# Filler turns, smaller first loads and paired compression groups in a two-block transformer kernel

## The edit

The memory tokens' first load of 512 columns becomes two of 256 columns, the second of them behind the first weights. The first half granule of weights is loaded, rounded, subtracted and multiplied in two quarters of its own. TensorE turns the identity into an unused bank six times after the gains and eight times between the second and the third block of tokens. The compression runs two groups behind every second granule, and its later loads are issued by twos.

```diff
@@ Gemm / Stage, first granule only
+                if b == 0:
+                    act.wait_ge(e.s_opening.sem, e.s_opening.at(1))
+                    e.nc.scalar.activation(e.WH[0][:, 0:n // 4], e.RAW[0][:, 0:n // 4], ACT.Copy).then_inc(e.s_openhi.sem, 1)
+                    act.wait_ge(e.s_opening_next.sem, e.s_opening_next.at(1))
+                    e.nc.scalar.activation(e.WH[0][:, n // 4:n // 2], e.RAW[0][:, n // 4:n // 2], ACT.Copy).then_inc(self.hi.sem, 1)
+                    continue
...
+            if self.opening(j) and b == 0:
+                for k, ready, done in ((0, (e.s_openhi.sem, e.s_openhi.at(1)), e.s_openlo), (1, (self.hi.sem, self.hi.at(1)), self.lo)):
+                    part = slice(k * n // 4, (k + 1) * n // 4)
+                    dve.wait_ge(*ready)
+                    e.nc.vector.tensor_tensor(e.WL[0][:, part], e.RAW[0][:, part], e.WH[0][:, part].bitcast(F32), ALU.subtract).then_inc(done.sem, 1)
+                continue
...
-                sp.dma_start(dst[:, 0:2], self.view(c, q)[:, 0:2]).then_inc(e.s_opening.sem, 16)
+                for k, part in enumerate((e.s_opening, e.s_opening_next)):
+                    sp.dma_start(dst[:, k:k + 1], self.view(c, q)[:, k:k + 1]).then_inc(part.sem, 16)
+                self.prev.second(sp)
                 sp.dma_start(dst[:, 2:4], self.view(c, q)[:, 2:4]).then_inc(e.s_load[0].sem, 16)
...
@@ First
         if j == 0:
             sp.dma_start(e.CT[:, 0:P], i["consts"][:, 0:P]).then_inc(e.s_ident.sem, 16)
-        if j < 4:
+            sp.dma_start(e.PR[:, :, 0:2 * P], i["mem"][0].rearrange("(m p) d -> p m d", p=P)[:, :, 0:2 * P]).then_inc(e.s_early.sem, 16)
+        if 0 < j < 4:
...
+    def second(self, sp):
+        sp.dma_start(e.PR[:, :, 2 * P:CHUNK], e.i["mem"][0].rearrange("(m p) d -> p m d", p=P)[:, :, 2 * P:CHUNK]).then_inc(e.s_mem[0].sem, 16)
...
         e.nc.tensor.transpose(e.PS[:, 3, 0:16], e.ROWS[0:16, 0, :], e.CT[0:16, 0:16]).then_inc(e.s_gturned.sem, 1)
+        self.busy(0)
+
+    IDLE = 6, 8
+
+    def busy(self, part):
+        e = self.e
+        for _ in range(self.IDLE[part]):
+            e.nc.tensor.transpose(e.PS[:, 2, 0:P], e.CT[:, 0:P], e.CT[:, 0:P])
...
@@ Turn.turn
         for k in range(4 * q, 4 * q + 4):
+            if k == 2 and self.early is not None:
+                self.first.busy(1)
             self.ready(pe, k)
...
@@ Even.sync
-        i = s if s < 4 else s - self.COMPRESS - 2
-        if 0 <= i < 2 * self.GROUPS and (s < 4 or i >= 4):
+        two = s - self.COMPRESS - 4
+        for i in (s,) if s < 4 else (two, two + 1) if 4 <= two < 2 * self.GROUPS and two % 2 == 0 else ():
...
@@ Even.tensor
-        i = s - self.COMPRESS
-        if 0 <= i < 2 * self.GROUPS:
+        two = s - self.COMPRESS
+        for i in (two - 1, two) if 0 < two < 2 * self.GROUPS and two % 2 else ():
```

More of the change, by code:

```diff
@@ L336, in build @@
         e.s_opening = Signal(ctx, nc, "s_opening", 16)
+        e.s_early = Signal(ctx, nc, "s_early", 16)
+        e.s_opening_next = Signal(ctx, nc, "s_opening_next", 16)
+        e.s_openhi = Signal(ctx, nc, "s_openhi")
+        e.s_openlo = Signal(ctx, nc, "s_openlo")
         e.s_part = Signal(ctx, nc, "s_part")
@@ L352, in build @@
         flow.add(First)
-        flow.add(Gemm, evac="kv", prep=Norm(e, e.PR[:, :, 0:D], GC_MEM, loaded=e.s_mem, lead=STREAM), beside=Constants(e))
+        flow.add(Gemm, evac="kv", prep=Norm(e, e.PR[:, :, 0:D], GC_MEM, loaded=e.s_mem, lead=STREAM, early=e.s_early), beside=Constants(e))
         even = Even(e)
@@ L516, in split_hi @@
                 self.prep.turn_hi(act, 0, (b,))
-                part = (e.s_opening, self.load[0])[b]
-                act.wait_ge(part.sem, part.at(1))
+                if b == 0:
[4 more added lines that the diff above has]
+                    continue
+                act.wait_ge(self.load[0].sem, self.load[0].at(1))
             free = self.used.at(j * 2 + b - HL + 1)
@@ L703, in tensor @@
                     pe.wait_ge(prep.alo.sem, prep.alo.at(2 * q + b + 1))
-                pe.wait_ge(self.lo.sem, self.lo.at(2 * j + b + 1))
+                opening = self.opening(j) and b == 0
+                if not opening:
+                    pe.wait_ge(self.lo.sem, self.lo.at(2 * j + b + 1))
                 wh, wl = (x[(2 * j + b) % HL][:, 0:2 * w].rearrange("p (k n) -> p k n", n=w) for x in (e.WH, e.WL))
@@ L707, in tensor @@
                     kk = q * 4 + b * 2 + k
+                    if opening:
+                        part = (e.s_openlo, self.lo)[k]
+                        pe.wait_ge(part.sem, part.at(1))
                     for m in range(MT):
@@ L904 @@
 class Turn:
-    gain = None
+    gain, early = None, None
     def __init__(self, e, tile, lead=None):
@@ L917, in follow @@
     def follow(self, prev):
+        if self.early is not None:
+            self.first = prev
         if self.lead is not None and self.final is None:
@@ L1020, with __init__ @@
 class Norm(Turn):
-    def __init__(self, e, src, gain, loaded=None, lead=None):
+    def __init__(self, e, src, gain, loaded=None, lead=None, early=None):
         super().__init__(e, lambda k, m: src[:, m, k * P:(k + 1) * P], lead)
@@ L1027, in __init__ @@
             self.final = [(part.sem, part.at(1)) for part in loaded]
+        self.early = early
         self.src, self.gain = src, gain
@@ L1032, in ready @@
     def ready(self, pe, k):
-        if k % 4 == 0:
+        if self.early is not None and k == 0:
+            pe.wait_ge(self.early.sem, self.early.at(1))
+        elif k % 4 == (0 if self.early is None or k > 3 else 2):
             pe.wait_ge(*self.final[k // 4])
@@ L1039, in after_hi @@
         if q == 2:
+            if self.early is not None:
+                act.wait_ge(self.early.sem, self.early.at(1))
             for part in self.final:
```

## What the kernel has to compute

```python
mem_n = rms_norm(mem, mem_norm_gain)                    # mem: 256 x 2048
kv = jnp.einsum('bmd,dc->bmc', mem_n, w_kv)             # 2048 x 1024, for each of 2 layers
...
h = rms_norm(x, norm_gain[0])
proj = jnp.einsum('bsd,dc->bsc', h, even_w_in[0])
...
def compress(t, pe, w1, w2):                            # for keys and for values
    blk = t[:, cmp_gather] + pe[:, None, :]             # windows of 32 tokens, stride 16
    blk = blk.transpose(0, 1, 3, 2, 4).reshape(B, n_cmp, G, NSA_CMP_LEN * Dh)
    hid = jax.nn.silu(jnp.einsum('bcgf,fh->bcgh', blk, w1))   # w1: 4096 x 256
    return jnp.einsum('bcgh,hd->bcgd', hid, w2)
```

## Where the time went without the edit

| | before |
|---|---|
| time, median of 3 runs | 3047.24 us (3045.77 to 3049.77) |
| the profiled execution: time, span | 3047.33 us, 3045.5 us |
| TensorE products busy | 3028.7 us, 99% |
| TensorE weight loads busy | 2530.5 us, 83% |
| VectorE, ScalarE busy | 1723.0 us, 1546.8 us |
| TensorE waits for data in 0 to 420 us | identity 2.9 us, tokens 3.2 us, low half of weights 2.4 us |
| DMA | 551.84 MB, mean 181 GB/s |

### One profiled run, no edit

The page is one execution under the profiler, slowest core; times in us unless marked ns, Lnnn a source line. Parts: engine busy times, 40 slices in busy tenths (PEclk is TensorE's granted clock), DMA queues, the critical chain, the costliest instruction groups (busy, mean ns, idle before and its releaser), DMA issues.

```text
span 3045.5 us, 37391 instructions
## 1 busy us (share of the span) xinstructions
PE 3028.7 (99%) x14291; PEld 2530.5 (83%) x14291; DVE 1723.0 (57%) x2010; ACT 1546.8 (51%) x2124; POOL 290.5 (10%) x212
## 2 busy tenths in 40 slices
PE   8999999999999999999999999999999999999999
PEld 7888888988888888888888888888888888888887
DVE  5556655589555685544444555568855444444555
ACT  5546555555554664543444444467845434444443
POOL 1042200145000340000000000001000000000000
PEclk9999999999999999999999999999999999999999
DMA  8664435555445544556555555565455556555554
GB/s 297 217 214 154 132 129 173 161 184 176 143 161 180 182 150 139 181 185 200 185 187 182 196 193 193 187 208 174 142 196 180 193 179 194 191 179 194 193 194 150
DMA packets 256433, 551.84 MB, mean 181 GB/s; under 512 B 9696, under 2 KB 42720, under 8 KB 245568
## 3 DMA queue, kind: packets, MB, share of 16 engines
q1 hardware_dynamic: 255536, 548.79, 54.4%
q0 software_dynamic: 752, 1.48, 0.2%
q10 hardware_dynamic: 32, 0.01, 0.0%
HBM read 548.14 MB, written 2.10 MB: 181 GB/s over the span
## 4 chain that ended last, share of the span: by engine, by line
PE 61%; issue 1%; ACT 1%; POOL 0%; DVE 0%; DVEq 0%
PE psum L2305 31%; PE psum L2443 16%; PE psum L711 11%; PE psum L2581 2%; PE psum L2274 1%; PE psum L2032 0%; PE psum L934 0%; POOL proj L1218 0%; PE psum L1404 0%; POOL rotation_temps L1218 0%; ACT weights_hi L522 0%; DVE weights_lo L534 0%; PE psum L2564 0%; POOL proj L1241 0%; ACT rnn_decay L2618 0%
## 5 line engine op out<-in xcount | busy, mean ns | idle before, releaser
L534 DVE TENSOR_TENSOR weights_lo<-weights,weights_hi 128x1024 fp32r<-128x1024 f32 (+2 forms) x1016 | 1271.4, 1262 | 1015.4 <-ACT weights_hi L522 1013.8
L522 ACT ACTIVATE weights_hi<-weights 128x1024 fp32r<-128x1024 f32 (+2 forms) x1016 | 1053.5, 1047 | 1205.3 <-PE psum L711 564.5
L711 PE MATMUL psum<-weights_hi,act_hi 128*128 128x512 f32 (+3 forms) x1952 | 765.7, 392 | 4.0 <-DVE weights_lo L534 3.8
L711 PE MATMUL psum<-weights_hi,act_lo 128*128 128x512 f32 (+3 forms) x1952 | 750.3, 384 | 0.0
L711 PE MATMUL psum<-weights_lo,act_hi 128*128 128x512 f32 (+3 forms) x1952 | 749.5, 384 | 0.0
L2305 PE MATMUL psum<-weights_hi,act_hi 128*128 128x512 f32 x1408 | 549.8, 390 | 0.0
L2305 PE MATMUL psum<-weights_hi,act_lo 128*128 128x512 f32 x1408 | 548.1, 389 | 0.0
L2305 PE MATMUL psum<-weights_lo,act_hi 128*128 128x512 f32 x1408 | 547.8, 389 | 0.0
L711 PEld LDWEIGHTS psum<-weights_hi,act_hi 128*128 128x128 f32 x1952 | 367.5, 188 | 75.9 <-issue 10.6
L711 PEld LDWEIGHTS psum<-weights_hi,act_lo 128*128 128x128 f32 x1952 | 367.4, 188 | 68.2
L711 PEld LDWEIGHTS psum<-weights_lo,act_hi 128*128 128x128 f32 x1952 | 367.9, 188 | 63.0
(11 more groups left out here) (257 smaller groups left out, 1899.4 us busy)
## 6 DMA issues: line engine op xcount, KB each, us to landing
weights<-in_ffn_w_gate SPq DMA_DIRECT2D x88, 1024.0 KB, 5.2
weights<-in_ffn_w_up SPq DMA_DIRECT2D x88, 1024.0 KB, 5.1
weights<-in_ffn_w_down SPq DMA_DIRECT2D x88, 1024.0 KB, 4.8
weights<-in_odd_w_in SPq DMA_DIRECT2D x40, 1024.0 KB, 5.1
weights<-in_even_w_in SPq DMA_DIRECT2D x36, 1024.0 KB, 5.1
weights<-in_w_out SPq DMA_DIRECT2D x32, 1024.0 KB, 5.0
weights<-in_rnn_w_in SPq DMA_DIRECT2D x32, 1024.0 KB, 5.4
weights<-in_attn_w_qkv SPq DMA_DIRECT2D x24, 1024.0 KB, 5.2
```

What stands on the lines that cost most here:

```text
L522: e.nc.scalar.activation(e.WH[(2 * slot + b) % HL][:, 0:n // 2], e.RAW[slot][:, b * n // 2:(b + 1) * n // 2], ACT.Copy).then_inc(self.hi.s ...
L534: e.nc.vector.tensor_tensor(e.WL[s][:, 0:n // 2], e.RAW[slot][:, b * n // 2:(b + 1) * n // 2], e.WH[s][:, 0:n // 2].bitcast(F32), ALU.subt ...
L711: last = e.nc.tensor.matmul(e.PS[:, banks.start + m, 0:w], a, x, start=(kk == 0 and n == 0), stop=(kk == KT - 1 and n == 2))
```

## Measured

Change in run time: -0.22%.

| | before | changed |
|---|---|---|
| median of 9 runs | 3047.31 us (3045.77 to 3049.77) | 3040.80 us (3039.13 to 3042.66) |
| ratio, 95% interval | | 0.9978 (0.9970 to 0.9987) |
| the profiled execution: time, span | 3047.33 us, 3045.5 us | 3040.86 us, 3039.2 us |

The kernel became 6.5 us faster, 0.21%. The sum of the prediction, 4.8 us, was 1.7 us too small; the time lies inside the range, and just beyond the 0.2% within which the likeliest case was put.

The account below looks back on a forecast made before the run. TensorE, busy for 99% of the span, was taken as the bound. Start of the products 1.5, clock 1.7 and compression 1.6 sum to 4.8 us, so 3047.24 becomes 3042.4 us; range 3039.8 to 3045.6.

Parts of the forecast that it names:

- the likeliest case: Whole kernel: the time stays within 0.2% of the kernel before; chance 0.75.
- the opening and the compression add up: Whole kernel: TensorE is busy 99% of the span, so an opening ended sooner ends the kernel sooner; gains sum to 4.8 us.
- An earlier first product: Opening: smaller first token loads and quarter weight splits start the products sooner, near 9.0 in place of 10.77; gain 1.5 us.
- Full speed from the first product: Opening: fourteen filler turns keep TensorE busy, so the first twelve products take nearer 2.7 than 4.6 us; gain 1.7 us.
- Compression by twos: Compression: pairing the 16 groups removes eight passages at 0.2 us each, the products stay; gain 1.6 us.
- The way to slower: Late tokens, weights and paired loads: TensorE waits about 1 us per six late pairs; with cold clock near 3050 us; slower 0.03.
- the case that had 0.22: Whole kernel: faster by over 0.2%; chance 0.22.

## Looking back

### Why the prediction was right, and what it mis-sized

**That the opening and the compression add up, and nothing gives them back: right.** The forecast took TensorE as the bound, so that each microsecond saved there ends the kernel sooner; it has no wait for data between the opening and 420 us. In the traces the changed kernel is 3.73 us ahead of the kernel before when the compression starts, 6.39 behind it and 6.3 at the end of the span. With the changes of the opening alone (smaller loads and splits, and fillers) the lead was 3.98 us ahead of the compression and 3.97 behind it; with the groups paired and nothing else the compression became 2.66 us shorter, as with both. The times agree, but less sharply: the opening alone took 3043.94 us and the pairs alone 3044.51, against 3046.79 before, gains of 2.9 and 2.3, with intervals of about 3 us to either side; with both it was 3040.80 against 3047.31, 6.5.

**An earlier first product, forecast at 1.5 us: right in mechanism, 1.99 measured.** It moved from 10.77 to 8.78. The first turn came at 4.99 and not at 5.3, and the second half of the tokens was turned by 8.8 and not by 9.3. With the filler turns taken out, and nothing else, the first product is already at 8.94, so nearly all of it is due to the smaller first loads and splits.

**Full speed from the first product, forecast at 1.7 us: right in the profiled execution, 1.78 measured.** The filler turns, whose result nobody reads, were to bring TensorE to full speed before its first product. The first twelve products take 2.81 us in place of 4.59. With the fillers taken out the kernel took 3042.92 us and the twelve 4.93 us, so that they ended at 13.87: the smaller loads alone bring that end only 1.5 us forward, because more of the earlier products run at half speed. The sum counts on this gain, but it doesn't come each time: of five profiled executions with fillers four had full speed at the first product, and one, with gaps of 0.50 and 0.79 us between its turns, came to it only at 12.55, and its twelve ended at 13.78, as without fillers. The Trainium skill, in "TensorE: Matmul & The Clock Gate", Part 1: The HAM clock gate, says that activity releases the engine from 1.2 to 2.4 GHz and that the point at which it does so varies between runs, by half a microsecond either way. Steps of 0.43 and 0.23 us for 512 columns are these two levels, and the traces agree that the point varies, but by far more: with the same six and eight fillers it came between 6.3 us (the opening alone) and 12.55.

**Compression by twos, forecast at 8 x 0.2 = 1.6 us: the step that was mis-sized; 2.66 measured.** The forecast put 0.2 us on each of the eight passages from full-width products to a group of the compression and back that the pairing removes. This is 1.1 of the 1.7 us by which the sum fell short. The rows before held the larger number. A group alone made the way between its two neighbours 0.88 us long in place of 0.23, and stretched the step behind it from 0.23 to 0.34; that is 0.76 us for a group. In a pair the second group costs 0.44. The difference, 0.32, is in the main what TensorE pays for going from products over 128 columns of its array to products over 32 and back. A turn of the identity, of full width, put between the two groups of each of six pairs made each of them 0.39 us longer, though a turn costs 0.11 and no number format changes there; eight such turns between full-width products cost 0.11 each and nothing more. The forecast had 0.25 us per group of idle weight loads in hand and rounded it down, although the exit has a cost of its own: the weight load behind a group starts 0.41 us after the last one has ended.

**The main cause** of the 6.5 us, by the profiled executions: 3.8 us from the opening (1.5 by the smaller loads and splits, 2.3 by the fillers that bring TensorE to full speed ahead of the products) and 2.7 us from the compression, 2.6 of them from eight fewer detours from full-width products to 32-column ones and back.

**The way to slower, by late loads, waits of about 1 us for each of six pairs and a cold clock: not seen in the changed kernel.** The added load issues did not reach TensorE; the tokens' later turns follow the products without a wait, and the compression weights loaded by twos came in time in every trace: between 20 and 420 us TensorE shows no wait for data in any of them.

**The chances** put 0.75 on a change within 0.2% and the time went 0.21% down, with an interval of 0.13 to 0.30%. The sum was small beside that limit, so a term off by 1.1 us was enough to cross it. The outcome thus fell into the case that had 0.22.

### What to carry to other kernels

Narrow products (here 32 columns of the array) between full-width ones pay about 0.3 us for each detour, so put them side by side. Read such a cost from the last neighbour ahead to the second one behind, since the exit shows only in the step after.

Before the first data arrive, idle TensorE time can be filled with products whose result nobody reads; here it took 2.3 us off the end of the first twelve. Don't count it as a gain in each execution (four of five profiled ones had it), and first make the first load small, because the fillers don't bring the first product forward (8.78 us with them, 8.94 without).

Before explaining a spread of the times, look in the trace for stretches at a lower granted clock; the profile of one execution can't stand for all.

### What the hardware showed that was not expected

- In the opening, the granted clock of the window of the kernel before from 10.80 to 14.40 us reads 1.00, while the products in it step by 0.43 us in place of 0.23. The step told the speed; the granted clock did not.
- A gap of 0.98 us behind the filler turns left TensorE at full speed in one execution, in which it had got there within them; 0.79 us went with a slow opening in another, in which the fillers had passed at half speed. The moment of full speed lay between the filler turns (6.3 us at the earliest) and the eighth product (12.55).
- After 32 products of 15 columns each (3.6 to 4.3 us), the next large products stepped by 0.35 us in place of 0.19 for 416 columns, ten of them in one profiled execution of the changed kernel and some fourteen in another; with nine and twelve fillers in the opening, 200 us earlier, none did in the profiled execution, and nothing ties that to the fillers.
- Behind a group of 32-column products the weight loads idle for 0.41 us, whether the full-width neighbour is of the rounded type or of plain float32. On the way in it is 0.35 us behind a rounded product of 512 columns and 0.12 behind a plain float32 turn of 128, so this idle time is not the price: the turn between two groups cost 0.28 us beyond its own 0.11.
